# Strassen weight sums by accumulating transfers, with the seven products in another order

## What was changed

The sums are no longer made by GpSimd's adder: GpSimd issues transfers from HBM that add to the block in place (`accum_op=ADD`). As a transfer only adds, signs move to the inputs: the first difference and the mixed inputs are formed with other signs, and the final factor is -0.5. The sums are now u1 = a21 + a22, u2 = u1 + a11, u3 = a11 + a21 and u4 = u2 + a12. The products follow one list, `ORDER`, in which u4 and a22 of a duo come after products of the next duo. There are six block buffers in place of five and a buffer for sums; two each serve a11 with u3, and a21 with u1, u2 and u4. Gate and up weights lie in HBM so that a block is 4 KB in a row for each partition. All low parts of the hidden rows go to VectorE.

```diff
+def product_order():
+    order = [("a11", 0), ("u1", 0), ("a12", 0), ("u2", 0), ("a11", 1), ("u3", 0), ("u1", 1), ("u4", 0), ("a12", 1),
+             ("u2", 1), ("a22", 0), ("u3", 1)]
+    for g in range(2, DUOS):
+        order += [("a11", g), ("u1", g), ("u4", g - 1), ("a12", g), ("u2", g), ("a22", g - 1), ("u3", g)]
+    return order + [("u4", DUOS - 1), ("a22", DUOS - 1)]
...
+def block_of(name, g):
+    if name in ("a11", "u3"):
+        return EDGE[g % 2]
+    if name in ("a21", "u1", "u2", "u4"):
+        return CORNER[g % 2]
+    return 4 if name == "a12" or g == DUOS - 1 else 5
...
-def weight_sums_gpsimd(K, w, s, g, *which):
...
-            tt(w, K.sums, a21, a22, ADD, ("s1", s, g))
...
-            tt(w, K.sums, K.sums, a11, SUB, ("s2", s, g))
...
-            tt(w, a11, a11, a21, SUB, ("s3", s, g))
...
-            tt(w, a12, a12, K.sums, SUB, ("s4", s, g))
+def block_sum_gpsimd(K, w, s, name, g):
...
+    which, half = {"u1": (n + "_up", 1), "u2": (n + "_gate", 0), "u3": (n + "_up", 0), "u4": (n + "_gate", 1)}[name]
+    if name == "u1":
+        w.wait_ge(*K.counts[f"raw{buffer}"]["a21", s, g])
+    else:
+        before = {"u2": "u1", "u3": "a11", "u4": "u2"}[name]
+        w.wait_ge(*K.V["w", K.slot[s, before, g]])
+    w.e.dma_start(K.blocks[buffer], K.io[which][i, g, half], accum_op=ADD).then_inc(
+        *K.counts[f"sum{buffer}"].up((name, s, g), by=16))
...
 def swiglu_vector(K, w, s, nxt, gain):
...
+    for n, (name, g) in enumerate(ORDER):
...
+        weights_lo(K, w, c + n + 4)
...
+            combined_vector(K, w, s, name, g)
+        if name == "u2" and g:
+            second_up_vector(K, w, s, g - 1)
+        if name == "u1" and g > 4:
+            low_vector(K, w, s, g - 5)
...
-    for f in range(7, FF):
-        if low_on_vector(f):
-            low_vector(K, w, s, f)
+    for f in range(6, FF):
+        low_vector(K, w, s, f)
...
 def swiglu_gpsimd(K, w, s, nxt):
     for g in range(DUOS):
-        weight_sums_gpsimd(K, w, s, g, 4)
...
+        block_sum_gpsimd(K, w, s, "u2", g)
+        block_sum_gpsimd(K, w, s, "u3", g)
         if g < DUOS - 1:
-            weight_sums_gpsimd(K, w, s, g + 1, 1, 2)
...
+            block_sum_gpsimd(K, w, s, "u1", g + 1)
+        block_sum_gpsimd(K, w, s, "u4", g)
```

More of the change, by code:

```diff
@@ L111, in wait_ge, with dma_start @@
         return None
-    def dma_start(self, out, in_):
+    def dma_start(self, out, in_, accum_op=None):
         return Done()
@@ L173, in __init__ @@
         self.sems = [sem(n) for n in ("tensor_sums", "vector_out", "scalar_out", "gpsimd_out")]
-        inputs = ("consts", "consts1", "raw2", "raw3", "raw4", "params0", "params", "x0", "x1", "x2", "x3", "x4", "x5", "x6", "x7", "ssm_bc", "pool_w", "w2a2", "g2", "nsa_w2")
+        inputs = ("consts", "consts1", "raw2", "raw3", "raw4", "raw5", "sum0", "sum1", "sum2", "sum3", "params0", "params", "x0", "x1", "x2", "x3", "x4", "x5", "x6", "x7", "ssm_bc", "pool_w", "w2a2", "g2", "nsa_w2")
         moved = ["raw0", "raw1", "shuffle", "turned0", "turned1", "other0", "other1", "out", "lag_zeros", "lags_out", "lags_in0", "lags_in1"]
@@ L214, in __init__ @@
         self.rT, self.gg = mem[:, self.limit:self.limit + 4], mem[:, self.limit + 8:self.limit + 16]
-        self.sums = mem[:, self.hmem_at + 6656:self.hmem_at + 6656 + SLOT]
-        self.homes = {}
+        self.slot = {}
         self.blocks = self.raws + [self.cst[:, a:a + SLOT] for a in (384, 384 + SLOT, 384 + 2 * SLOT)]
+        self.blocks.append(mem[:, self.hmem_at + 6656:self.hmem_at + 6656 + SLOT])
         self.chunks, self.loads, self.first = weight_order(self, io)
@@ L319, in down_parts @@
     return DOWN if o == 0 else (DOWN[1], DOWN[2], DOWN[0])
+def product_order():
[4 more added lines that the diff above has]
+    return order + [("u4", DUOS - 1), ("a22", DUOS - 1)]
+ORDER = product_order()
+EDGE, CORNER = (3, 0), (2, 1)
+def block_of(name, g):
[4 more added lines that the diff above has]
+    return 4 if name == "a12" or g == DUOS - 1 else 5
 def weight_order(K, io):
@@ L357, in weight_order, with swiglu @@
     rows("w_odd_out", range(8))
-    def swiglu(s, n, i):
+    def swiglu(s, n, i, ahead=0):
         first[s] = len(chunks)
-        gate, up = io[n + "_gate"][i], io[n + "_up"][i]
-        home = {"a11": 3, "a21": 2, "a22": 0, "a12": 1, "next": 4}
-        for g in range(DUOS):
[L364 to L383, removed]
@@ new lines, in swiglu, with block @@
+        rows_of = {"a11": (n + "_gate", 0), "a12": (n + "_gate", 1), "a21": (n + "_up", 0), "a22": (n + "_up", 1)}
+        for m, (name, g) in enumerate(ORDER):
+            buffer = block_of(name, g)
+            kind = f"raw{buffer}" if name[0] == "a" else f"sum{buffer}"
+            K.slot[s, name, g] = first[s] + m
+            chunks.append(Chunk(SLOT, K.blocks[buffer], kind, (name, s, g)))
+        def block(name, g, at=None):
+            which, half = rows_of[name]
+            buffer = block_of(name, g)
+            load = Load(K.blocks[buffer], io[which][i, g, half], buffer, (name, s, g), emptied.get(buffer))
+            loads.insert(len(loads) - ahead if g == 0 else len(loads), load)
+            last = {"a11": "u3", "a21": "u4"}.get(name, name)
+            emptied[buffer] = ("V", ("w", K.slot[s, last, g]))
@@ L384, in swiglu @@
+        for g in range(DUOS):
+            for name in ("a11", "a21", "a12"):
+                block(name, g)
+            if g:
+                block("a22", g - 1)
+        block("a22", DUOS - 1)
         for o in range(8):
@@ L386, in swiglu, with late_blocks @@
                 rows(n + "_down", [o], P * len(part), at=P * part[0], i=i)
-    def late_blocks(event):
+    def late_blocks(event, inputs):
         for buffer in (2, 3, 4):
             emptied[buffer] = ("V", event)
-    late_blocks(("even_y2", 7))
+        emptied[5] = ("V", inputs)
+    late_blocks(("even_y2", 7), (("x", 1), 0))
     swiglu(3, "ffa", 0)
@@ L399, in weight_order @@
     rows("w_ab_out", range(8), 512, at=512)
-    late_blocks((("x", 4), 0))
+    late_blocks((("x", 4), 0), (("x", 4), 0))
     swiglu(5, "ffb", 0)
-    swiglu(6, "ffa", 1)
+    swiglu(6, "ffa", 1, 12)
     first[7] = len(chunks)
@@ L415, in weight_order @@
     rows("w_cd_out", range(8))
-    late_blocks((("x", 7), 0))
+    late_blocks((("x", 7), 0), (("x", 7), 0))
     swiglu(8, "ffb", 1)
@@ L727, in out_gpsimd @@
             difference_gpsimd(K, w, s, nxt, o)
-            if o == 7:
-                weight_sums_gpsimd(K, w, nxt, 0, 1, 2, 3)
+            if o == 3:
+                block_sum_gpsimd(K, w, nxt, "u1", 0)
         square_gpsimd(K, w, nxt, o, K.ss, K.sq)
@@ L736, in difference_gpsimd @@
         w.wait_ge(*K.V[("x", s), o])
-        tt(w, K.hidden.t1_sum[o], K.x[:, o, HT:T], K.x[:, o, 0:HT], SUB, ("difference", nxt, o))
-def weight_sums_gpsimd(K, w, s, g, *which):
[L742 to L750, removed]
-            tt(w, K.sums, a21, a22, ADD, ("s1", s, g))
-        elif n == 2:
-            w.wait_ge(*K.counts[a11_count]["a11", s, g])
-            w.wait_ge(*K.V["w", c + 1])
-            tt(w, K.sums, K.sums, a11, SUB, ("s2", s, g))
-        elif n == 3:
-            w.wait_ge(*K.V["w", c])
-            tt(w, a11, a11, a21, SUB, ("s3", s, g))
-        else:
-            w.wait_ge(*K.V["w", c + 3])
-            tt(w, a12, a12, K.sums, SUB, ("s4", s, g))
+        tt(w, K.hidden.t1_sum[o], K.x[:, o, 0:HT], K.x[:, o, HT:T], SUB, ("difference", nxt, o))
+def block_sum_gpsimd(K, w, s, name, g):
+    buffer = block_of(name, g)
+    n, i = {3: ("ffa", 0), 5: ("ffb", 0), 6: ("ffa", 1), 8: ("ffb", 1)}[s]
+    which, half = {"u1": (n + "_up", 1), "u2": (n + "_gate", 0), "u3": (n + "_up", 0), "u4": (n + "_gate", 1)}[name]
[6 more added lines that the diff above has]
+        *K.counts[f"sum{buffer}"].up((name, s, g), by=16))
 def first_half_vector(K, w, s, j, gain):
@@ L784, in second_half_vector @@
                              op1=SUB).then_inc(*K.V.up(("t3", s, j)))
+    w.e.scalar_tensor_tensor(out=sums[:, 2 * HT:3 * HT], in0=K.x[:, k, 0:HT], scalar=g, in1=H.scaled[:, 0:HT],
+                             op0=MUL, op1=SUB).then_inc(*K.V.up(("below", s, j)))
     w.wait_ge(*K.V["t3", s, j])
[L786 to L789, removed]
+    w.e.scalar_tensor_tensor(out=sums[:, HT:2 * HT], in0=sums[:, 0:HT], scalar=-1.0, in1=H.scaled[:, 0:HT],
+                             op0=MUL, op1=SUB).then_inc(*K.V.up(("t2", s, j)))
+    w.wait_ge(*K.V["below", s, j])
+    w.e.tensor_tensor(sums[:, 2 * HT:3 * HT], sums[:, 0:HT], sums[:, 2 * HT:3 * HT], SUB).then_inc(
+        *K.V.up(("sums", s, j)))
     w.wait_ge(*K.A["b2", s, j])
@@ L1757, in odd_gpsimd @@
         difference_gpsimd(K, w, 1, 3, o)
-        if o == 7:
-            weight_sums_gpsimd(K, w, 3, 0, 1, 2, 3)
+        if o == 3:
+            block_sum_gpsimd(K, w, 3, "u1", 0)
         square_gpsimd(K, w, 2, o, E.sum, E.prods)
@@ L1785, in __init__, with operand, product_tensor @@
         self.p6 = self.product = K.mem[:, at + 11264:at + 11776]
```

(149 more changed lines are left out.)

## What the kernel has to compute

```python
def swiglu(h, w_gate, w_up, w_down):          # h: 512 x 1024
    return (silu(h @ w_gate) * (h @ w_up)) @ w_down   # 2816 hidden columns
...
x = x + 0.5 * swiglu(rmsnorm(x, ffa_norm[layer]), ffa_gate[layer], ffa_up[layer], ffa_down[layer])
h = rmsnorm(x, mix_norm[layer])
...                                            # attention and recurrent mixers
x = x + mix
x = x + 0.5 * swiglu(rmsnorm(x, ffb_norm[layer]), ffb_gate[layer], ffb_up[layer], ffb_down[layer])
```

## Where the time went without the edit

| | |
|---|---|
| median of 3 runs | 2797.72 us |
| the profiled execution: its own time, its span | 2800.81 us, 2798.6 us |
| TensorE (PE) busy | 2569.9 us, 92% |
| VectorE (DVE) busy | 2091.0 us, 75% |
| ScalarE (ACT) busy | 1138.3 us, 41% |
| GpSimd (POOL) busy | 893.1 us, 32% |
| chain that ended last | PE 43%, DVE 38%, ACT 8%, POOL 6%, issue 2%, DMA 2% |
| HBM read | 225.27 MB |
| mean granted TensorE clock | 0.962 of full speed |

### Its profile

How to read it: one execution, slowest core, us unless ns; L and a number is a source line. 1 busy time by engine, 2 the same in 40 slices (tenths; PEclk the granted TensorE clock), 3 DMA queues, 4 the chain that set the end, 5 groups by cost and what they waited for, 6 DMA issues and landing times.

```text
span 2798.6 us, 40800 instructions
## 1 busy us (share of the span) xinstructions
PE 2569.9 (92%) x17060; PEld 2194.0 (78%) x17060; DVE 2091.0 (75%) x2388; ACT 1138.3 (41%) x1820; POOL 893.1 (32%) x637
## 2 busy tenths in 40 slices
PE   8899998798999998887999998999999989899998
PEld 7677877698978666765999888998877646799976
DVE  8875996899963587758998649999354565898953
ACT  3235545543432543524334434344233455443431
POOL 5711002545520013203455314455002133445520
PEclk9899999899999999998999999999999989999999
DMA  4432111233233222112332332333323310233222
GB/s 152 92 94 87 57 53 65 82 93 88 80 119 106 72 83 68 44 32 77 97 91 84 91 112 72 100 100 103 100 79 121 122 39 9 90 104 93 77 87 85
DMA packets 100144, 237.90 MB, mean 85 GB/s; under 512 B 15084, under 2 KB 16364, under 8 KB 99192
## 3 DMA queue, kind: packets, MB, share of 16 engines
q1 hardware_dynamic: 86704, 212.46, 24.4%
q0 software_dynamic: 4752, 11.82, 1.8%
q10 hardware_dynamic: 8504, 11.01, 1.2%
HBM read 225.27 MB, written 5.79 MB: 83 GB/s over the span
## 4 chain that ended last, share of the span: by engine, by line
PE 43%; DVE 38%; ACT 8%; POOL 6%; issue 2%; DMA 2%; ACTq 0%; DVEq 0%; POOLq 0%
PE ps L427 42%; DVE part L513 19%; POOL mem L444 5%; DVE mem L444 4%; ACT part L502 4%; DVE mem L457 2%; DVE mem L1909 1%; DVE mem L1917 1%; DVE mem L1905 1%; DVE mem L1886 1%; PE ps L438 1%; DVE mem L1891 1%; DVE mem L462 1%; DVE part L1857 1%; DMA cst<-in_ffb_up 1%
## 5 line engine op out<-in xcount | busy, mean ns | idle before, releaser
L427 PE MATMUL ps<-part,part 128*128 128x256 f32 (+2 forms) x12942 | 2222.0, 334 | 145.2 <-DVE mem L1891 81.4
L427 PEld LDWEIGHTS ps<-part,part 128*128 128x128 f32 (+1 forms) x12942 | 1960.4, 194 | 405.2 <-DVE mem L1891 90.3
L513 DVE TENSOR_TENSOR part<-mem,part 128x1024 fp32r<-128x1024 f32 (+2 forms) x463 | 663.8, 1440 | 305.3 <-ACT part L502 304.8
L502 ACT ACTIVATE part<-mem 128x1024 fp32r<-128x1024 f32 (+2 forms) x463 | 463.4, 1011 | 724.4 <-POOL mem L444 438.1
L444 POOL TENSOR_TENSOR mem<-mem 128x1024 f32<-128x1024 f32 (+6 forms) x166 | 267.9, 1614 | 611.1 <-DVE part L513 183.3
L427 PE MATMUL ps<-mem 64*64 64x64 f32 (+14 forms) x3336 | 219.9, 278 | 34.8 <-ACT mem L2801 8.2
L585 POOL TENSOR_TENSOR mem<-mem 128x512 f32<-128x512 f32 x62 | 81.5, 1314 | 471.2 <-ACT mem L577 469.0
L427 PEld LDWEIGHTS ps<-mem 64*64 64x64 f32 (+6 forms) x3336 | 145.1, 149 | 94.1 <-issue 34.4
L513 DVE TENSOR_TENSOR part<-cst,part 128x1024 fp32r<-128x1024 f32 x88 | 192.8, 2190 | 0.1
L444 POOL TENSOR_TENSOR mem<-mem,cst 128x1024 f32<-128x1024 f32 (+1 forms) x45 | 111.9, 2487 | 80.8 <-DVE part L513 79.5
L444 POOL TENSOR_TENSOR mem<-cst 128x1024 f32<-128x1024 f32 x32 | 87.0, 2719 | 135.0 <-DMA cst<-in_ffa_up 71.8
(11 more groups left out here) (229 smaller groups left out, 1950.1 us busy)
## 6 DMA issues: line engine op xcount, KB each, us to landing
cst<-in_ffa_up SPq DMA_DIRECT2D x38, 512.0 KB, 3.8
cst<-in_ffb_up SPq DMA_DIRECT2D x38, 512.0 KB, 3.7
mem<-in_ffa_gate SPq DMA_DIRECT2D x30, 512.0 KB, 4.9
mem<-in_ffb_gate SPq DMA_DIRECT2D x30, 512.0 KB, 4.9
mem<-in_ffa_down SPq DMA_DIRECT2D x32, 448.0 KB, 3.4
mem<-in_ffb_down SPq DMA_DIRECT2D x32, 448.0 KB, 3.4
mem<-in_w_odd SPq DMA_DIRECT2D x24, 512.0 KB, 3.2
mem<-in_w_ab SPq DMA_DIRECT2D x22, 512.0 KB, 3.2
```

The source lines that it names most:

```text
L427: return e.matmul(out, l, r, start=start, stop=stop, skip_group_check=True)
L502: w.e.activation(K.wts[c % NH].h[:, 0:chunk.n], chunk.raw, ACT.Copy).then_inc(*K_A.up(("w", c)))
L513: w.e.tensor_tensor(t.l, chunk.raw, t.hf, SUB).then_inc(*K.V.up(("w", c)))
```

## Expected

The prediction took TensorE's 2.66 us wait per 23.08 us duo, for a VectorE delayed beside GpSimd's sums, as the bound. Of 117 us over 44 duos it counted about 90, forecasting 2705 us, range 2660 to 2830.

## Measured

The kernel now needs 4.4% less time.

The kernel after takes 2675.62 us (median of 4 runs, 2663.22 to 2679.94), the kernel before in the same session 2798.2 us (2786.67 to 2802.36). The ratio is 0.9561, 95% interval 0.9518 to 0.9604: faster by 4.4%, or 122.6 us. The profiled execution spans 2674.9 us against 2798.6 us.

A forecast was written before the change was run, and what follows sets the result against it.

The forecast's parts named there:

- The wait for line 1891: In each duo TensorE stands 2.66 us of 23.08 until VectorE's sum on line 1891; the change should remove this.
- VectorE is late because its splits take up to 3.42 us beside the additions: VectorE's splits (line 513) take 1.21 us undisturbed but up to 3.42 us beside GpSimd's weight sums, making VectorE late.
- 44 duos times 2.66 us, 117 us, of which 90 count: Removing TensorE's wait saves 117 us over 44 duos; about 90 us counted, given stage ends and transitions to down products.
- The turn to the down products: The transitions to the down products get more VectorE work, one reason to count about 90 us instead of 117.
- VectorE keeps about 16 us a duo: VectorE's work per duo, an estimate including all low parts of the hidden rows, stays under TensorE's 20.42 us.
- At twice a load's price the traffic takes 20.6 us, TensorE's time: If an accumulating byte costs two loads, a duo's DMA traffic totals 20.6 us; at one load's price, 13.7 us.
- The slower case, three times a load: Accumulating transfers at three times a load's engine time make a duo 27.5 us, DMA-bound; kernel near 2990 us.
- Latencies to about 8 us stay hidden: The new order leaves roughly three products (8.7 us) between one sum's split and the next's, hiding transfer latencies to about 8 us.

## Afterwards

### Why the prediction was right, and where its reason was short

The main cause: before, four additions a duo on GpSimd stood in a closed chain with the loads and the splits (VectorE's subtractions that make the low part of each weight block), and additions and subtractions drew each other out, so that a duo took 22.4 to 23.4 us (mean of the seven middle duos of a layer) while TensorE's seven products need 20.2. The kernel before with its additions replaced by fills of the same length, all waits kept, took 2682.6 us against 2791.42 (ratio 0.9605), nearly the whole gain. The change takes the additions away (ratio 0.9561), and a duo takes 20.0 to 20.8 us.

- *"The wait for line 1891"*, a VectorE sum that frees TensorE's next product, *"should go."* Right. From the first VectorE sum to the first down product of the four layers TensorE's waits fell from 92.2 to 11.5 us, and in the middle of the first layer it has none in 120 us.
- *VectorE is late because its splits take up to 3.42 us beside the additions.* Half right; here the reason was short. With seven unrelated additions a duo put back on GpSimd after the change, the split took 1709 ns again and VectorE was 98% busy, yet the kernel took 2679.14 us (ratio 0.9611). In before the slow steps were links of one chain: load, add, split, add, split, late split, load. It could be read before the change from the chain of waits, which in that stretch went through VectorE, GpSimd, ScalarE and DMA and not through TensorE. The prediction's reason holds for a part: VectorE's drawn-out work alone was 20.7 to 21.3 us a duo before, 0.5 to 1.1 us more than TensorE's, of the 2.2 to 3.2 us that a duo lost. No run has the disturbance without the chain in the old order, so this division is worked out and not shown. The Trainium skill, "SBUF — State Buffer", section "Who interferes with whom", says that a VectorE instruction with two inputs in the SBUF contends with a GpSimd instruction that reads the SBUF, "not with one that only writes it"; these runs agree for the split: it took 1222 ns beside fills, 1709 ns beside additions.
- *44 duos times 2.66 us, 117 us, of which 90 count.* This term was mis-sized, and that the four layers became 110 us shorter between first sum and first down product, so near to 117, is luck. TensorE's waits in that stretch fell by 81 us: the duo read for the prediction waited longer than most, as line 1891 released 81.4 us in 44 duos, 1.85 us each and not 2.66. The other 30 us are a term that the prediction did not have: TensorE's busy time in the same stretch fell from 952.8 to 922.5 us. The granted clock, a mean over its two levels of 1.2 and 2.4 GHz, was 0.96 to 0.98 of 2.4 GHz there while TensorE stood still once in each duo, and 0.99 to 1.00 when it ran on. The whole kernel gained 122.6 us where 92.7 were forecast; 10.6 us of the difference between the two profiled executions lie ahead of the first layer, in code that did not change. The turn to the down products, for which the prediction took something off, did not suffer from the low parts on VectorE: with them shared with GpSimd again the four stretches took about 16 us longer.
- *VectorE keeps about 16 us a duo.* Right: 91.26 us busy in 120 us is 15.3 us in a duo of 20.16.
- *At twice a load's price the traffic takes 20.6 us, TensorE's time.* The price was 1.98 loads a byte. The total stayed below, at 88% of a duo, because loads themselves became cheaper: 2.83 us of all engines per MB (29.7% of 120 us for 12.58 MB) against 3.28 before (25.8% of 100 us for 7.87 MB). The blocks now lie in rows of 4 KB; that this is the reason is likely, but no run changed the rows alone. The slower case, three times a load, did not come.
- *Latencies to about 8 us stay hidden.* Right, and only through the order. The transfers landed 7.3 to 8.5 us after issue (medians by buffer). With the products put back in the old order, and the loads and the work on their results moved with them, two transfers a duo stood in the chain and the kernel took 2806.53 us (ratio 1.0087). Where there are no sums to wait for, the old order costs nothing: the kernel before with no sums took 2667.85 us (ratio 0.9556). So the order is what lets transfers replace additions; whether it would also have taken GpSimd's own sums off the chain is open, as no run makes the sums on GpSimd in the new order.

### What to carry to other kernels

When the chain of waits of a full-looking engine's stage runs through the other engines, follow it until it closes, and compare its length with the work of the busy engine: here 23.08 us against 20.2. Compare each other engine's work, drawn out as it is, with that too. Two instructions that held each other up cost about half a per cent here where nothing waited for the additions and 4% where both were links, so test the link and the disturbance apart: a fill of the same length keeps the link, unrelated additions keep the disturbance. Moving such a link to a longer transfer pays only if the order of the work leaves room for the transfer.

### What the runs showed of the hardware

- An accumulating transfer of 512 KB into the SBUF took 1.98 times the DMA engines' time of a plain load of the same size (58.7% against 29.7% for 12.58 MB each), and landed in 7.3 to 8.5 us (medians by buffer) with the DMA engines 88% busy.
- By its fit, the Trainium skill's "DMA: Bandwidth & Descriptors", section "Anatomy of one DMA — SWDGE (gpsimd) path", would give a transfer of this size 3.2 us (an estimate from that page). The measured medians are more than twice that, and the shortest accumulating transfer in the chain of waits shown above, with the products in the old order, took 5.05 us. All ran beside other transfers, and with the engines 88% busy plain loads took 4.7 to 9.0 us too (medians by buffer), so no run shows how much of it is the adding.
- Issuing an accumulating transfer took GpSimd 0.87 to 1.56 us, and 1.01 to 1.08 us on average while VectorE was 98% busy in the run with seven spare additions a duo.
- VectorE's operations with one input in the PSUM kept their time beside GpSimd's seven spare additions a duo (line 1894, 512 columns: 692 ns without, 678 with). Most of those with two SBUF inputs grew (line 1902, 512 columns: 692 to 1425 ns; line 1909: 692 to 1048), but one did not (line 1917: 682 and 678 ns), and no run shows why.
